# Four projection tiles of the first retention head, issued ahead of the last three output turns of attention

## What was changed

The matmuls of a tile `T` move into a function of their own. Ahead of the first of the last three turns TensorE now makes tiles 6, 7, 8 and 9 of head 0, and the retention stage leaves these four out. The tiles keep their banks (0 to 3), their weights and the semaphore that they count up; the other engines' programs are unchanged.

```diff
@@ pe_attn
+    last_turns = [ev for ev in PLAN2.post[-1] if ev[0] == "tr"]
...
             elif ev[0] == "tr":
+                if gs == len(steps) - 1 and ev == last_turns[0]:
+                    for a in EARLY_TILES:
+                        tile_unit(nc, t, s, 0, a)
                 turn(ev[1])
     pe.drain()
     meet(pe, s, 2, "pe")
...
+EARLY_TILES = (6, 7, 8, 9)
+
+
+def tile_unit(nc, t, s, h, a):
+
+    pe = nc.tensor
+    i = h % 2
+    b = B3["T", h, a]
+    if a == 6:
+        pe.wait_ge((s.wr_ld0, s.wr_ld1)[i], 16 * (h // 2 + 1))
+    c0 = 0 if a < 6 else 64
+    for t2 in range(2):
+        tt = a * 2 + t2
+        for kt in range(8):
+            ins = pe.matmul(t.PS[:, b, t2 * 256:t2 * 256 + 256 - c0], lhsT=hcols(t, kt, tt * 128, 128),
+                            rhs=t.WR[i][:, kt, c0:256], start=(kt == 0), stop=(kt == 7))
+    ins.then_inc(s.r_pe, 1)
...
@@ pe_ret
         if kind == "T":
-            if a == 6:
-                pe.wait_ge((s.wr_ld0, s.wr_ld1)[i], 16 * (h // 2 + 1))
-            c0 = 0 if a < 6 else 64
-            for t2 in range(2):
-                tt = a * 2 + t2
-                for kt in range(8):
-                    ins = pe.matmul(PS[:, b, t2 * 256:t2 * 256 + 256 - c0], lhsT=hcols(t, kt, tt * 128, 128),
-                                    rhs=t.WR[i][:, kt, c0:256], start=(kt == 0), stop=(kt == 7))
-            ins.then_inc(s.r_pe, 1)
+            if h or a not in EARLY_TILES:
+                tile_unit(nc, t, s, h, a)
```

## What the kernel has to compute

```python
h = _layernorm(x, MOD_EPS) * (1.0 + scale) + shift
qa, ka, va, za, qr, kr, vr, zr = jnp.split(h @ p['w_in'], IN_SPLITS, axis=-1)
oa = _diff_attention(qa, k_all, v_all, lam)                 # 8 heads
oa = oa * lax.rsqrt(jnp.mean(jnp.square(oa), axis=-1, keepdims=True) + LN_EPS)
oa = (oa * subln_g * (1.0 - lam_init) * jax.nn.silu(za)) @ p['w_pa']
of, sf = _retention_scan(qr, kr, vr, log_g[0], s0f)         # 8 heads, both directions
ob, sb = _retention_scan(qr[:, ::-1], kr[:, ::-1], vr[:, ::-1], log_g[1], s0b)
orr = (_layernorm(of + ob[:, ::-1]) * gn_g * jax.nn.silu(zr)) @ p['w_pr']
m = sigmoid(h @ w_gate)_a * oa + sigmoid(h @ w_gate)_r * orr
y = _layernorm(ALPHA * x + gate * (m @ p['w_out']), LN_EPS)
```

## Where the time went without the edit

| | |
|---|---|
| median of 3 executions | 1076.9 us (1075.97 to 1082.16) |
| the profiled execution | 1078.11 us |
| its slowest core (core 4), span | 1077.1 us |
| spans of all cores | 1069.6 to 1077.1 us |
| PE busy | 946.8 us (88%) |
| DVE busy | 573.1 us (53%) |
| ACT busy | 550.8 us (51%) |
| POOL busy | 362.8 us (34%) |
| PE's share of the chain that ended last | 69% |

### One profiled run, no edit

One profiled execution on the slowest core, in us unless ns is written; L12 is line 12 of the kernel. 1 busy time (PEld: TensorE's weight loads), 2 busy tenths in 40 slices (PEclk: granted clock), 3 DMA queues, 4 the chain that ended last, 5 costly groups with the idle time before them and its releaser, 6 DMA issues.

```text
span 1077.1 us, 26598 instructions; the slowest of 8 cores (1069.6 to 1077.1 us)
## 1 busy us (share of the span) xinstructions
PE 946.8 (88%) x9250; PEld 641.9 (60%) x9360; DVE 573.1 (53%) x1497; ACT 550.8 (51%) x830; POOL 362.8 (34%) x519
## 2 busy tenths in 40 slices
PE   1256998999989899898999889999999899999995
PEld 1245556666666666566666578888888543444462
DVE  1276447456564745655474536565565521224788
ACT  1187584865656566565657536666666511211110
POOL 2246224143322514333262112222222277623332
PEclk9998899999999999999999989999999999999998
DMA  9996130030301203030152302222255056788973
GB/s 171 211 281 127 33 55 6 12 51 2 60 2 27 35 12 50 2 60 3 26 75 27 55 2 36 36 36 37 36 74 124 6 86 110 106 179 142 183 184 146
DMA packets 58176, 78.25 MB, mean 73 GB/s; under 512 B 5568, under 2 KB 48320, under 8 KB 57792
## 3 DMA queue, kind: packets, MB, share of 16 engines
q0 software_dynamic: 42640, 38.80, 27.6%
q1 hardware_dynamic: 13536, 37.30, 10.5%
q10 hardware_dynamic: 1872, 0.44, 0.3%
HBM read 103.80 MB, written 11.53 MB: 107 GB/s over the span
## 4 chain that ended last, share of the span: by engine, by line
PE 69%; DVE 11%; issue 8%; DMA 7%; ACT 3%; POOL 1%; DVEq 0%; SPq 0%; ACTq 0%; POOLq 0%
PE PS L1533 14%; PE PS L855 12%; PE PS L1236 11%; PE PS L789 10%; PE PS L834 6%; PE PS L786 4%; PE PS L1241 4%; DMA s_wm<-w_mod 3%; PE PS L1579 3%; DMA s_XT<-xs 3%; DVE s_on L1078 2%; DMA s_WG<-wg 1%; DVE s_rs L1019 1%; ACT s_onr L1348 1%; DVE s_oa L1049 1%
## 5 line engine op out<-in xcount | busy, mean ns | idle before, releaser
L908 ACT ACTIVATE s_E<-PS 128x1024 bf16<-128x1024 f32 x304 | 298.5, 1020 | 179.1 <-PE PS L834 170.2
L855 PE MATMUL PS<-s_vS,s_E 128*128 128x129 bf16 x2176 | 171.1, 221 | 3.9 <-DVE s_oa L1049 3.8
L855 PEld LDWEIGHTS PS<-s_vS,s_E 128*128 128x128 bf16 x2176 | 133.9, 98 | 56.8 <-issue 36.7
L789 PE MATMUL PS<-s_hTa,s_WA 128*128 128x512 bf16 x520 | 141.2, 379 | 4.4 <-DVE s_hTa L608 0.9
L1131 POOL TENSOR_TENSOR s_ss<-s_ss,s_eps 128x2 f32<-128x2 f32 x48 | 9.5, 199 | 261.8 <-DVE s_o L1053 261.8
L1533 PE MATMUL PS<-s_hTa,s_WG 128*128 128x512 bf16 (+1 forms) x408 | 90.0, 372 | 5.8 <-DVE s_innT L1409 2.9
L834 PE MATMUL PS<-s_qT,s_kT 64*128 64x256 bf16 x1088 | 88.1, 273 | 3.5 <-ACT s_E L908 3.5
L1236 PE MATMUL PS<-s_WR,s_hTa 128*128 128x256 bf16 x768 | 89.9, 273 | 0.0
L1545 ACT ACTIVATE s_ta<-PS,s_bgTh 128x512 f32<-128x512 f32 (+1 forms) x26 | 17.0, 654 | 139.3 <-PE PS L1533 135.2
L1236 PEld LDWEIGHTS PS<-s_WR,s_hTa 128*128 128x128 bf16 x768 | 73.7, 98 | 7.9
L1101 POOL TENSOR_TENSOR s_rs<-s_rs,s_ropeS 128x512 f32<-128x512 f32 x48 | 60.7, 1265 | 36.3 <-DVE s_rs L1019 36.0
(11 more groups left out here) (182 smaller groups left out, 1716.5 us busy)
## 6 DMA issues: line engine op xcount, KB each, us to landing
s_WG<-wg POOLq DMA_DIRECT2D x16, 1024.0 KB, 11.5
s_XT<-xs SPq DMA_DIRECT2D x20, 512.0 KB, 12.5
s_WA<-wa POOLq DMA_DIRECT2D x8, 1024.0 KB, 12.0
s_WR<-wr POOLq DMA_DIRECT2D x8, 768.0 KB, 10.9
s_X<-xs SPq DMA_DIRECT2D x12, 512.0 KB, 7.3
y<-s_Z SPq DMA_DIRECT2D x11, 512.0 KB, 5.1
s_wm<-w_mod POOLq DMA_DIRECT2D x5, 1024.0 KB, 27.0
s_Z<-w_out SPq DMA_DIRECT2D x8, 512.0 KB, 5.2
```

The lines of the kernel that those rows point to most:

```text
L789: ins = pe.matmul(PS[:, b, :], lhsT=W[:, x, c0:c0 + 128], rhs=hcols(t, x, a * 512, 512), start=(x == 0), stop=(x == 7))
L855: ins = pe.matmul(PS[:, 4 + qt, m * 256:m * 256 + 129], lhsT=E[:, m, j, qt * 128:(qt + 1) * 128], rhs=vap, start=(kp == 0 and j == 0 and m ...
L908: act.activation(out=t.E[gs % 3], in_=PS[:, b:b + 2, :].rearrange("p m (j q) -> p m j q", j=2), func=AF.Exp, scale=0.125).then_inc(s.ex, 1)
```

## Forecast, written ahead of the run

The prediction took TensorE, busy without a gap behind the meeting, to bound the kernel. From savings of 4.8, 3.0 or 1.3 us, depending on the clock, it took about 3.5 us, giving 1073.4 us, range 1070.5 to 1076.8.

## On the chip

The kernel needs nearly the same time, 0.35% less.

With the change the kernel takes 1074.67 us (median of 16 executions) against 1078.22 us (median of 16) before. The ratio is 0.9965, with a 95% interval from 0.9954 to 0.9976: faster by 3.8 us (1078.22 x 0.0035; 2.6 to 5.0 us by the interval). Single executions in which one half of the chip ran slowly are left out of the ratio; they alone explain highest times such as 1181.99 us. The profiled execution took 1073.47 us; its slowest core is core 0, with 1072.4 us.

The account below looks back on a forecast made before the run.

Parts of the forecast that it names:

- the lead carries to the end: Behind the meeting: TensorE is busy without a gap, 6.00 of 6.00 us, so a head start should carry to the end.
- The four tiles were to take 5.6 us at full clock: Ahead of the turns: 32 matmuls of the same shape take 2.80 us, so the four tiles run from 616.7 to 622.3.
- The turns and the meeting were to come 2.6 us later: End of attention: turns 1.23 us apart, the last starting at 624.8, and the meeting over at 626.3, 2.6 us later.
- 4.8: Start of retention: TensorE at tile 0 when the meeting ends, before at 631.1, saving 4.8 us if the clock holds.
- it holds: Around the turns and restart: TensorE's clock does not fall, and 4.8 us are saved.
- it falls as before and costs 1.8 us: Around the restart: the clock falls as it did before the change, and 3.0 us are saved.
- all of some 7 us of low clock falls on busy matmuls and costs 3.5 us: Behind the restart: the whole low stretch hits busy matmuls, 3.5 us of the 4.8 are lost and 1.3 us stay.
- The slower case: Early tiles to retention: clock falls early and after the turns, meeting 4.5 us late, lead not kept: 1078 us.

## Review

### Why the forecast was right, and where its terms were off

Forecast were 3.5 us less and 1073.4 us; measured were 3.8 us less (2.6 to 5.0) and 1074.67 us. A "turn" is TensorE's transposition of one normalized output of attention, three of which stand last in that stage; the "meeting" behind them is the point where all five engines wait for each other. "Stretch" is the time from the start of attention's last four gate matmuls to the end of tiles 0 to 3 of retention, on each core of one profiled execution: 22.39 us in the mean before and 17.77 us with the change.

**The main cause.** Before the change TensorE idled for about 6 us at the end of attention: 2.4 us ahead of the first turn, until VectorE had normalized its input, 1.6 and 0.9 us ahead of the second and third, and 1.2 us at the meeting. The four tiles need only the layer's normalized input and weights whose load had been issued some 30 us earlier and takes at most 16.2 us (core 4), so they could run there. By the experiments it is this filled stretch that counts. With the same four tiles moved ahead of the meeting but behind the turns, the kernel stayed at its old time (ratio 0.9998, interval 0.9988 to 1.0008). With the tiles ahead of the turns and once more behind the meeting, so that the wait was filled but nothing left the path, it stayed there too (1.0002, 0.9993 to 1.0011). With both, the filled wait and the work off the path, it is 0.35% faster: 3.8 us (2.6 to 5.0), and the stretch is 4.6 us shorter in the mean of the cores. Up to the stretch nothing had changed: its start lies at 615.0 us in the mean of the cores in both kernels. Where the clock held, 7.2 us of tiles left the path behind the meeting, and the meeting came 1.7 us later. Some 2 of the 7.2 us are there only because the tiles had run at the low clock in that place.

**That the lead carries to the end** was forecast from TensorE being busy without a gap behind the meeting. It held: behind the meeting TensorE worked 10.0 of the first 10.0 us on core 0, and from the end of tiles 0 to 3 to the end of a core it took 432.9 to 439.8 us, and 434.6 to 439.0 us before.

**The four tiles were to take 5.6 us at full clock.** They took 5.44 us on all eight cores. The forecast had added two groups of 2.80 us, each of which counts the tail of its last matmul; measured from first start to the next start it is 5.28 us.

**The turns and the meeting were to come 2.6 us later.** The mechanism was right, its size too large: the meeting ended 1.7 us later. Half of the 0.9 us between lies in the tiles, which started 0.2 us earlier and took 0.3 us less than forecast. The other half lies behind them: the forecast took 1.23 us from turn to turn and 1.53 us from the last turn to the restart out of rows of the kernel before; with the change turns follow at 1.13 us and the restart at 1.32. The 0.1 us per turn is the clock: a turn took 0.37 us at the low clock and takes 0.27 now. Of the 0.2 us at the restart only 0.1 is the clock. With the same four tiles made a second time behind the meeting, the restart took 1.43 to 1.44 us although the turns ran at full clock; there, as before the change, it begins with tile 6, which waits for its weights first. So where the clock held, 5.5 us were saved (22.39 - 16.87), not 4.8. This is the term that was most mis-sized.

**The clock.** Three cases were laid out: it holds; it falls as before and costs 1.8 us; all of some 7 us of low clock falls on busy matmuls and costs 3.5 us. In one execution three kinds occurred side by side. The granted clock over the 20 us from the start of the gate matmuls was 1.00 on four cores, 0.91 on three and 0.83 on one (0.83 on all before), and tiles 0 to 3 took 7.15, about 8.6 and 9.94 us, so that the two falls cost 1.5 and 2.8 us. The mean loss was 0.9 us (17.77 - 16.87) where the forecast set 1.3 aside. Both misses point the same way, to 4.6 us in the mean against 3.5 forecast for the stretch; the kernel's 3.8 us lies between them. That it came so near to 3.5 us is partly luck: the two terms missed by 1.1 us together, and the interval of the kernel's time is too wide to show it. How many cores keep the clock in the other executions isn't known. The time forecast, 1073.4 us, is 1.3 us below the 1074.67 us measured although the gain was forecast well (3.5 against 3.8 us), because the base of three executions, 1076.9 us, became 1078.22 us with sixteen.

**The slower case**, clock low already under the early tiles and a lead lost at the start of retention, did not occur on any core: the early tiles took 5.44 us on all eight, and the lead was kept.

**What the change left.** The tiles all stood ahead of the first turn, and the forecast didn't ask whether they should. Two of the tiles alone, with the others back behind the meeting, already shortened the stretch by 3.5 us in the mean, since they fit into the 3.4 us until the first turn could start anyway; at full clock the third and fourth tile added 0.64 us, because they pushed the turns back. With two tiles ahead of the first turn and one ahead of each of the other two, the four brought the kernel to 0.9933 (0.992 to 0.9947), 7.2 us faster than before: the meeting came 1.7 us sooner than with the change, and the clock was 1.00 on all eight cores.

**Why equal cores differed.** The Trainium skill, "TensorE: Matmul & The Clock Gate", Part 1 (The HAM clock gate), says that the clock follows TensorE's recent activity and that the window in which this is judged is free-running, so that where it falls against the work differs from run to run. The traces agree, though they don't show the window itself: counted from the start of the gate matmuls, the eight cores with the change started the turns and the restart within 0.02 us of each other, and four kept 2.4 GHz while four fell to 1.2 GHz for a while.

### What to carry to other kernels

When an engine idles ahead of short dependent steps at the end of a stage, look for the next stage's work that needs none of them, and put it into each of the waits, in pieces about as long as the wait, not in one block ahead of the first step: the block delays the steps, and they delay everything that meets behind them. Take as many pieces as fit, and price those beyond by the delay they cause. And where a price is read from rows that ran at a low clock, look for the same work in rows at full clock before it is used for a place where the clock may hold.

### What the runs showed of the hardware

- The same slack did not always cost the clock. With the change TensorE stood idle 0.85, 0.85 and 1.05 us around three turns of 0.27 us each, in 3.6 us (621.87 to 625.45 on core 0), and the clock still fell on four of eight cores. The more idle time there was, the more cores lost it. With 1.2 us of idle time from the gate matmuls to tile 0 (the tiles dealt out among the turns) all eight kept it over the 20 us, with 2.8 us (the change) four, with 2.9 us (the four tiles made twice) three, with 3.4 us (only two tiles early) two, and none with 5.5 us (the tiles behind the turns) or 6.0 us (before). Each is one profiled execution.
- The restart behind the meeting, from the last turn's start to the first tile of retention, took 1.32 or 1.33 us at full clock. It took 1.43 us on the one core with two early tiles whose last turn took 0.37 us, 1.43 or 1.44 us at full clock when tile 6 came first, and 1.52 to 1.54 us before the change, with both.
- The cost of a fall came in steps with the change. The 64 matmuls of 128x256 behind the meeting took 7.15 us, 8.58 to 8.66 us, or 9.94 us, with nothing between. Before the change all eight cores showed 0.83 over the 20 us, and none showed 0.91 or 1.00.
